# Two attentions in one form: heads in pairs on 64 partitions, weights turned by a diagonal

### Which function is being tuned?

```python
def block_attention(q, k, v, allowed, log_decay=None):
    """Softmax attention swept over Q_BLOCK query blocks; keys limited to [0, block end].
    q,k (B,H,S,dk), v (B,H,S,dv), log_decay (B,H,S) cumulative log forget gate or None."""
    seq = q.shape[2]
    scale = q.shape[-1] ** -0.5
    outs = []
    for i in range(seq // Q_BLOCK):
        q0, q1 = i * Q_BLOCK, (i + 1) * Q_BLOCK
        s = jnp.einsum('bhqd,bhkd->bhqk', q[:, :, q0:q1], k[:, :, :q1]).astype(jnp.float32) * scale
        if log_decay is not None:
            s = s + (log_decay[:, :, q0:q1, None] - log_decay[:, :, None, :q1])
        tq = jnp.arange(q0, q1)[:, None]
        tk = jnp.arange(q1)[None, :]
        s = jnp.where(allowed(tq, tk), s, -jnp.inf)
        p = jax.nn.softmax(s, axis=-1).astype(v.dtype)
        outs.append(jnp.einsum('bhqk,bhkd->bhqd', p, v[:, :, :q1]))
    return jnp.concatenate(outs, axis=2)

def forgetting_attention(p, forget_bias):
    q, k, v, f_logit = jnp.split(p, [GROUP_WIDTH, 2 * GROUP_WIDTH, 3 * GROUP_WIDTH], axis=-1)
    log_f = jax.nn.log_sigmoid((f_logit + forget_bias).astype(jnp.float32))
    cum = jnp.cumsum(log_f, axis=1).transpose(0, 2, 1)
    out = block_attention(split_heads(q, FOX_HEADS), split_heads(k, FOX_HEADS),
                          split_heads(v, FOX_HEADS), frame_causal, cum)
    return merge_heads(out)

def latent_attention(p, positions, q_norm, kv_norm, w_uq, w_ukv):
    bsz, seq, _ = p.shape
    c_q, c_kv, k_rope = jnp.split(p, [MLA_Q_LORA, MLA_Q_LORA + MLA_KV_LORA], axis=-1)
    q = (rms_norm(c_q, q_norm) @ w_uq).reshape(bsz, seq, MLA_HEADS, MLA_NOPE + MLA_ROPE)
    kv = (rms_norm(c_kv, kv_norm) @ w_ukv).reshape(bsz, seq, MLA_HEADS, MLA_NOPE + MLA_V)
    q_nope, q_rope = jnp.split(q, [MLA_NOPE], axis=-1)
    k_nope, v = jnp.split(kv, [MLA_NOPE], axis=-1)
    cos, sin = rotary_cos_sin(positions, MLA_ROPE)
    q_rope = apply_rotary(q_rope, cos[:, :, None, :], sin[:, :, None, :])
    k_rope = apply_rotary(k_rope, cos, sin)
    q = jnp.concatenate([q_nope, q_rope], axis=-1).transpose(0, 2, 1, 3)
    k = jnp.concatenate([k_nope, jnp.broadcast_to(k_rope[:, :, None, :], (bsz, seq, MLA_HEADS, MLA_ROPE))],
                        axis=-1).transpose(0, 2, 1, 3)
    out = block_attention(q, k, v.transpose(0, 2, 1, 3), chunk_causal)
    return merge_heads(out)

    for l in range(DEPTH):
        h = rms_norm(x, norm_mix[l])
        proj = h @ w_in[l]
...
        x = x + y @ w_out[l]
        h = rms_norm(x, norm_ffn[l])
        x = x + hierarchical_moe(...)
```

### What does the change do?

Both attentions now go through one function that takes heads in pairs. The latent attention's scores are made in two parts: the plain 64 dimensions of two heads on partitions 0 to 63 and 64 to 127, and then the rotated 32 dimensions, in groups of 32 partitions, one for each head and bank of scores, accumulated onto the plain part. For that `prepare_mla` writes each head's rotated queries twice and the rotated keys four times. Its mask is an fp32 row in SBUF, added as VectorE moves scores from PSUM to SBUF and takes the extreme of each row in one instruction. In both attentions the inverse of the row's sum no longer multiplies the row: it scales the identity into a diagonal, and the block is turned by an ordinary matmul with that diagonal instead of by a transpose. Where scores need one bank, successive pairs use the two banks in turn. The weights of the latent attention lie where the residual rows were, so these rows are read back from HBM in `join`, in eight parts, and each is waited for before its addition.

```diff
+def attend(nc, k, who, v, chunk0, loads=None):
+
+
+
+
+
+
+    rotated = who == "mla"
+    Q, K = (k.Qn, k.Kn) if rotated else (k.Qf, k.Kf)
     pairs = [(i, h) for i in range(T) for h in range(0, HEADS, 2)]
     N = len(pairs)
     with Stage(nc) as st:
-        scores, maxed, exped, inv, normed = st.sem("scores"), st.sem("maxed"), st.sem("exped"), st.sem("inv"), st.sem("normed")
+        scored = [[st.sem(f"scored{j}_{n}") for n in range(2)] for j in range(2)]
+        maxed, exped, inv, inverted = st.sem("maxed"), st.sem("exped"), st.sem("inv"), st.sem("inverted")
         p_turned, pt_act, pt_dve = st.sem("p_turned"), st.sem("pt_act"), st.sem("pt_dve")
-        out_ready, out_took = st.sem("out_ready"), st.sem("out_took")
-        probs = over_again(nc, "probs_fox", [P, 8, S], F32, k.x_end)
-        pT = st.sb("pT_fox", [P, 4, T, P])
-        nmax = st.sb("nmax_fox", [P, 4])
-        total = st.sb("total_fox", [P, 4])
+        out_ready, out_took, mask_set = st.sem("out_ready"), st.sem("out_took"), st.sem("mask_set")
+        probs = over_again(nc, f"probs_{who}", [P, 8, S], F32, k.x_end)
+        pT = st.sb(f"pT_{who}", [P, 4, T, P])
+        nmax = st.sb(f"nmax_{who}", [P, 4])
+        total = st.sb(f"total_{who}", [P, 4])
+        diag = st.sb(f"diag_{who}", [P, 4, P])
+        mask = st.sb("mask_row", [P, S]) if rotated else None
...
+        one_bank = sum(i < 4 for i, _ in pairs)
...
+        def bank(p, j, n):
+
+            return 2 * j + (p % 2 if p < one_bank else n)
+
         with nc.Block() as block:
+            if rotated:
+                @block.gpsimd
+                def _(pool):
+                    nc.gpsimd.memset(mask[:, 0:S - P], 0.0).then_inc(mask_set, 1)
+                    nc.gpsimd.tensor_copy(mask[:, S - P:], k.c("mask_mla")).then_inc(mask_set, 1)
+                    pool.wait_ge(mask_set, 2)
+
+            if loads:
+                @block.sync
+                def _(sp):
+                    loads(st, sp)
+
             @block.tensor
             def _(pe):
                 def score(p):
                     i, h = pairs[p]
-                    if p >= 1:
-                        pe.wait_ge(maxed, 2 * p)
+                    if p >= (2 if p < one_bank else 1):
+                        pe.wait_ge(maxed, 2 * (p - 1) if p < one_bank else 2 * p)
                     for n in range(0, i + 1, 4):
                         m = min(4, i + 1 - n)
                         for j in range(2):
                             half = slice(j * HD, (j + 1) * HD)
-                            nc.tensor.matmul(k.ps[:, 2 * j + n // 4, 0:m * P], k.Qf[half, h // 2, i * P:(i + 1) * P],
-                                             k.Kf[half, h // 2, n * P:(n + m) * P], start=True, stop=True)
+                            nc.tensor.matmul(k.ps[:, bank(p, j, n // 4), 0:m * P], Q[half, h // 2, i * P:(i + 1) * P],
+                                             K[half, h // 2, n * P:(n + m) * P], start=True, stop=not rotated)
+                    if rotated:
+                        for n in range(0, i + 1, 4):
+                            m = min(4, i + 1 - n)
+                            for j in range(2):
+                                group = slice(j * HD + n // 4 * ROPE, j * HD + (n // 4 + 1) * ROPE)
+                                nc.tensor.matmul(k.ps[:, bank(p, j, n // 4), 0:m * P], k.Qr[group, h // 2, i * P:(i + 1) * P],
+                                                 k.Kr[group, n * P:(n + m) * P], start=False, stop=True).then_inc(scored[j][n // 4], 1)
+                        return
                     for j in range(2):
-                        nc.tensor.matmul(k.ps[:, 2 * j + i // 4, (m - 1) * P:m * P], k.ident_b[:], k.mask_fox[:], start=False,
-                                         stop=True, skip_group_check=True).then_inc(scores, 1)
+                        nc.tensor.matmul(k.ps[:, bank(p, j, i // 4), (m - 1) * P:m * P], k.ident_b[:], k.mask_fox[:], start=False,
+                                         stop=True, skip_group_check=True).then_inc(scored[j][0], 1)
 
                 def turn(p):
                     for g in range(of_pair[p], of_pair[p + 1]):
                         u, b0, m = groups[g]
                         if b0 == 0:
-                            pe.wait_ge(normed, u + 1)
+                            pe.wait_ge(inverted, u + 1)
                         if g >= 2:
                             emptied(pe, g - 2)
                         for b in range(m):
-                            last = nc.tensor.transpose(k.ps[:, 4 + g % 2, b * P:(b + 1) * P],
-                                                       probs[:, u % 8, (b0 + b) * P:(b0 + b + 1) * P], k.c("ident"))
+                            last = nc.tensor.matmul(k.ps[:, 4 + g % 2, b * P:(b + 1) * P],
+                                                    probs[:, u % 8, (b0 + b) * P:(b0 + b + 1) * P], diag[:, u % 4, :],
+                                                    start=True, stop=True)
                         last.then_inc(p_turned, 1)
...
                 def take(u):
-                    i, h = pairs[u // 2]
-                    dve.wait_ge(scores, u + 1)
+                    p, j = u // 2, u % 2
+                    i, h = pairs[p]
+                    dve.wait_ge(scored[j][0], p + 1)
+                    if rotated and i >= 4:
+                        dve.wait_ge(scored[j][1], p + 1 - one_bank)
                     if u >= 8:
-                        dve.wait_ge(p_turned, of_pair[u // 2 - 3])
-                    src = k.ps[:, 2 * (u % 2):2 * (u % 2) + 2, :].rearrange("p b n -> p (b n)")[:, 0:keys(u)]
-                    nc.vector.tensor_tensor_reduce(probs[:, u % 8, 0:keys(u)], src, k.less[:, h + u % 2, 0:keys(u)], -1.0, 3.0e38,
+                        dve.wait_ge(p_turned, of_pair[p - 3])
+                    first = bank(p, j, 0)
+                    src = k.ps[:, first:first + 1 + i // 4, :].rearrange("p b n -> p (b n)")[:, 0:keys(u)]
+                    more = mask[:, S - keys(u):] if rotated else k.less[:, h + j, 0:keys(u)]
+                    nc.vector.tensor_tensor_reduce(probs[:, u % 8, 0:keys(u)], src, more, -1.0, 3.0e38,
                                                    ALU.add, ALU.min, nmax[:, u % 4:u % 4 + 1]).then_inc(maxed, 1)
 
-                def normalise(u):
+                def invert(u):
 
                     dve.wait_ge(exped, u + 1)
                     t = total[:, u % 4:u % 4 + 1]
                     nc.vector.reciprocal(t, t).then_inc(inv, 1)
                     dve.wait_ge(inv, u + 1)
-                    r = probs[:, u % 8, 0:keys(u)]
-                    nc.vector.tensor_scalar(r, r, t, None, ALU.mult).then_inc(normed, 1)
+                    if u >= 4:
+                        dve.wait_ge(p_turned, of_pair[u // 2 - 1])
+                    nc.vector.tensor_scalar(diag[:, u % 4, :], k.c("ident"), t, None, ALU.mult).then_inc(inverted, 1)
...
+def mla_loads(k, st, sp, l):
+
+    wo_in, gain_in = st.sem("wo_in"), st.sem("gain_in")
+    sp.dma_start(k.wo[:], k.w_out[bass.ds(l, 1)].rearrange("a (c p) n -> p (a c) n", p=P)).then_inc(wo_in, 16)
+    sp.dma_start(k.gain[:], bc(k.norm_ffn[bass.ds(l, 1), :], P, D)).then_inc(gain_in, 16)
+    sp.wait_ge(wo_in, 16)
+    sp.wait_ge(gain_in, 16)
...
-            for h in range(HEADS):
-                nc.tensor.transpose(k.ps[0:MLA_D, 6, h * P:(h + 1) * P], qn[:, t % 2, h, :], k.c("ident"))
-                last = nc.tensor.transpose(k.ps[0:MLA_D, 7, h * P:(h + 1) * P], kn[:, t % 2, h, :], k.c("ident"))
+            for n, (part, bank) in enumerate([(qn, 6)] * 4 + [(kn, 7)] * 3):
+                cols = slice(n % 4 * P, (n % 4 + 1) * P)
+                last = nc.tensor.transpose(k.ps[:, bank, cols], part[:, t % 2, cols], k.c("ident"))
             last.then_inc(qk_turned, 1)
...
-            nc.vector.tensor_tensor(qn[:, t % 2, :, HD:HD + HR], rot[:, 0, :, 0, :], rot[:, 1, :, 1, :], ALU.subtract)
-            nc.vector.tensor_tensor(qn[:, t % 2, :, HD + HR:], rot[:, 0, :, 1, :], rot[:, 1, :, 0, :], ALU.add)
-            nc.vector.tensor_copy(kn[:, t % 2, :, HD:],
-                                  bc(kr[:, t].rearrange("p i r -> p (i r)").unsqueeze(1), P, HEADS, ROPE)).then_inc(qk_ready, 1)
+
+            both = qn[:, t % 2, GW:].rearrange("p (h g i r) -> p h g i r", h=HEADS, g=2, i=2)
+            for i, op in enumerate((ALU.subtract, ALU.add)):
+                nc.vector.tensor_tensor(both[:, :, :, i, :], bc(rot[:, 0, :, i, :].unsqueeze(2), P, HEADS, 2, HR),
+                                        bc(rot[:, 1, :, 1 - i, :].unsqueeze(2), P, HEADS, 2, HR), op)
+            nc.vector.tensor_copy(kn[:, t % 2, GW:].rearrange("p (g r) -> p g r", g=4),
+                                  bc(kr[:, t].rearrange("p i r -> p (i r)").unsqueeze(1), P, 4, ROPE)).then_inc(qk_ready, 1)
...
-            nc.vector.tensor_copy(k.KT[0:MLA_D, :, t * P:(t + 1) * P],
```

(87 more changed lines are left out.)

2 lines of the change are left out of this document (removed).

### What did one profiled run look like?

One profiled execution on the slowest core, in us unless ns is written; L12 is line 12 of the kernel. 1 busy time (PEld: TensorE's weight loads), 2 busy tenths in 40 slices (PEclk: granted clock), 3 DMA queues, 4 the chain that ended last, 5 costly groups with the idle time before them and its releaser, 6 DMA issues. The chain is left out here.

```text
span 2118.9 us, 26981 instructions
## 1 busy us (share of the span) xinstructions
PE 1813.1 (86%) x10160; PEld 1457.6 (69%) x10168; DVE 1214.6 (57%) x1800; ACT 951.7 (45%) x1452; POOL 704.3 (33%) x384
## 2 busy tenths in 40 slices
PE   4999998788994999998279999887989849999970
PEld 4888976556883777777268899574668737777750
DVE  4431246766426788886464212775663278888855
ACT  4212345345212777775222122643552137777741
POOL 2000001300001899997110000031000029999953
PEclk9999999999995999999689999998899869999995
DMA  7111110040005899996541111000401179999936
GB/s 242 40 60 41 41 41 2 1 169 1 30 40 213 319 363 373 371 359 215 227 123 40 60 41 61 1 1 0 169 1 47 43 262 365 366 365 361 359 131 251
DMA packets 124223, 328.35 MB, mean 155 GB/s; under 512 B 31160, under 2 KB 54968, under 8 KB 121536
## 3 DMA queue, kind: packets, MB, share of 16 engines
q1 hardware_dynamic: 105376, 293.04, 37.9%
q0 software_dynamic: 18720, 33.60, 4.3%
HBM read 306.61 MB, written 54.56 MB: 170 GB/s over the span
## 5 line engine op out<-in xcount | busy, mean ns | idle before, releaser
L2108 DVE TENSOR_TENSOR w_low<-w_raw,w_high 128x2048 fp32r<-128x2048 f32 x130 | 376.3, 2927 | 117.7 <-ACT w_high L2034 117.6
L2034 ACT ACTIVATE w_high<-w_raw 128x2048 fp32r<-128x2048 f32 x192 | 362.8, 1914 | 52.8 <-DMA w_raw<-in_expert_w_up_dram 39.8
L1864 POOL TENSOR_TENSOR w_low<-w_raw,w_high 128x2048 fp32r<-128x2048 f32 x62 | 285.9, 4612 | 45.5 <-ACT w_high L2034 44.3
L1962 PE MATMUL banks<-w_high,xT_hi 128*128 128x512 f32 x512 | 215.4, 421 | 21.4 <-issue 14.9
L1232 POOL MEMSET Cg<- 128x512 f32 x2 | 1.0, 524 | 632.5 <-POOLq L163 632.5
L196 POOL TENSOR_SCALAR ssq<-ssq 128x1 f32<-128x1 f32 x56 | 17.8, 318 | 571.1 <-ACT over L1563 448.2
L1963 PE MATMUL banks<-w_high,xT_lo 128*128 128x512 f32 x512 | 205.0, 400 | 0.0
L1964 PE MATMUL banks<-w_low,xT_hi 128*128 128x512 f32 x512 | 204.4, 399 | 0.0
L475 PE MATMUL banks<-h_hi,w_hi 128*128 128x512 f32 x448 | 179.4, 400 | 10.6 <-DVE h_lo L598 8.0
L476 PE MATMUL banks<-h_lo,w_hi 128*128 128x512 f32 x448 | 177.4, 396 | 0.0
L477 PE MATMUL banks<-h_hi,w_lo 128*128 128x512 f32 x448 | 177.4, 396 | 0.0
(11 more groups left out here) (327 smaller groups left out, 4009.6 us busy)
## 6 DMA issues: line engine op xcount, KB each, us to landing
w_raw<-in_expert_w_gate_dram SPq DMA_DIRECT2D x128, 512.0 KB, 5.7
w_raw<-in_expert_w_up_dram SPq DMA_DIRECT2D x128, 512.0 KB, 14.0
w_raw<-in_expert_w_down_dram SPq DMA_DIRECT2D x64, 1024.0 KB, 16.1
w_ring<-in_w_in_dram SPq DMA_DIRECT2D x18, 1024.0 KB, 5.3
y_rows_in<-y_rows SPq DMA_DIRECT2D x16, 1024.0 KB, 9.2
x_saved<-x_res SPq DMA_DIRECT2D x16, 512.0 KB, 10.3
x_res<-x_saved SPq DMA_DIRECT2D x2, 4096.0 KB, 13.5
wo<-in_w_out_dram SPq DMA_DIRECT2D x2, 4096.0 KB, 23.3
```

What stands on the lines that cost most here:

```text
L1864: nc.gpsimd.tensor_tensor(low[:, n % RAW, :], raw[:, n % RAW, :], high[n % HIGH][:], ALU.subtract).then_inc(low_pool, 1)
L1962: nc.tensor.matmul(out, hi, w_hi[:, :, c, :], start=(part == 0 and c == 0), stop=False)
L2034: nc.scalar.activation(high[n % HIGH][:], raw[:, n % RAW, :], ACT.Copy).then_inc(high_set, 1)
L2108: nc.vector.tensor_tensor(low[:, n % RAW, :], raw[:, n % RAW, :], high[n % HIGH][:], ALU.subtract).then_inc(low_dve, 1)
```

### How long did it take before?

| | us |
|---|---|
| time, median of 3 runs | 2127.56 (2120.46 to 2128.98) |
| profiled execution, its own time | 2120.84 |
| span in the profile | 2118.9 |
| TensorE matmuls busy | 1813.1 (86%) |
| TensorE weight loads busy | 1457.6 (69%) |
| VectorE busy | 1214.6 (57%) |
| ScalarE busy | 951.7 (45%) |
| GpSimd busy | 704.3 (33%) |

### Did it help?

Change in run time: +3.0%.

| | before | after |
|---|---|---|
| time, median, us | 2126.35 (4 runs, 2120.46 to 2128.98) | 2190.64 (4 runs, 2185.03 to 2191.11) |
| profiled execution, span, us | 2118.9 | 2189.3 |
| TensorE matmuls busy, us (records) | 1813.1 (10160) | 1888.5 (10856) |
| VectorE busy, us | 1214.6 | 1182.2 |
| ScalarE busy, us | 951.7 | 955.6 |

The changed kernel takes 1.0297 times as long, with a 95% interval of 1.0284 to 1.0310: 64 us slower. A fourth run of the kernel before (2125.14 us) has moved its median from 2127.56 to 2126.35 us.

A forecast was written before the change was run, and what follows sets the result against it. TensorE was taken to set the pace in both attentions once rows are long. Two latent stages at +7 us and two forgetting ones at +10 us make +34 us, less 2 for eviction waits: 2160 us, range 2134 to 2184.

The forecast's parts named there:

- the diagonal: TensorE, both attentions: two records a block for a plain fp32 matmul, 0.11 us more a block, 16 us a stage, 64 us gross.
- VectorE's lighter load: Both attentions: VectorE loses the normalising pass but does not end the waits on long rows, so its saving is worth little.
- The short rows and the second bank of the forgetting attention: Forgetting attention: idle time in short rows and a free second bank swallow about 6 of 16 us, leaving +10 us.
- The latent attention gives back 9 us a stage: Latent attention: +0.9 us a pair on 6.1, 11 us a stage; the short rows return some 4 us, leaving +7 us.
- the deeper pipeline: Latent attention, short rows: deeper pipelining returns some 4 us a stage.
- the saving in the scores: Latent attention at six blocks: split scores make a pair of heads 0.4 us cheaper, while its turning grows by 1.3 us.
- 2 us less for waits on evictions that now hide: Final term of the sum: waits on evictions that now hide take 2 us off the +34 us.
- The strongest way to the other side: Turning: plain matmuls by the diagonal run at the transposes' pace, no 64 us gross, time near 2105 us; faster had 0.12.
- The return of the residual rows: In join: reading the residual rows back should hide, as the first add comes late; no cost priced.

### Why the forecast had the direction right and half the size

The change made the kernel 64 us slower (2126.35 to 2190.64 us); 32 us were forecast.

**The main cause is the diagonal.** An fp32 transpose leaves one record on TensorE for a block of 128 x 128, an ordinary fp32 matmul with the scaled identity leaves two, each of about 0.12 us, and TensorE is busy nearly all the time in both attentions (76.33 of 79.90 us and 96.62 of 100.10 us in the first layer). Over 576 blocks that is as much as the whole loss: with the transposes and the normalising pass put back into the changed kernel it took 2128.18 us, 1.0018 times the kernel before (0.9998 to 1.0037), and with the diagonal alone put into the kernel before that kernel took 2185.27 us, 59 us more. The forecast priced this step at 16 us in each of the four attention stages, 64 us gross. Between the changed kernel with the transposes and the one with the diagonal the stages show 15.0, 15.7, 14.7 and 15.7 us. This step was right, and so was the reading that VectorE's lighter load (32 us less over the kernel) is worth little: the stages grew by nearly the full price of the records.

**What failed is what the forecast took off again.** It let 32 of the 64 us come back, and nearly none did.

- *The short rows and the second bank of the forgetting attention swallow 6 of 16 us.* With the diagonal alone its stage grew by 14.3 us, from 67.9 to 82.2 us, so the idle time swallowed about 2 us. With everything of the change except the diagonal it took 64.9 us, 3.0 us less than before, but the half clock at its start was gone as well (6.8 us before, none then). By the half of it that would be worth 3.4 us. Two further runs, which change only the latent attention, had 3.4 us of half clock in the forgetting stage of one layer and none in the other, with the same instructions, and the stages differed by 1.0 and 1.1 us (79.9 to 78.9, 79.9 to 78.8); at that rate 6.8 us are worth about 2 us. So 1 us at most is left for the second bank. The stage grew by 11.9 us on average where 10 were forecast, a small miss, and the clock gave part of what the forecast had from idle time and bank.
- *The latent attention gives back 9 us a stage, 5 by its scores and 4 by the deeper pipeline, and so grows by 7 us.* This is the step that failed. The stage grew by 20.8 and 16.2 us, and this is most of the missing time. With everything of the change except the diagonal its stages took 84.4 and 82.2 us, against 79.3 and 81.7 us before: nothing came back. The runs show four things in its place. First, the saving in the scores, 0.4 us a pair of heads, was multiplied over all rows, and it is there only on long ones: scores and mask of a pair fell from 3.22 to 2.76 us at seven blocks, but at four blocks a pair went from about 2.04 to 2.12 us. (The forecast took 1.8 us for the plain part from a timeline that it read as six blocks and that shows scores of eight; at seven the plain part measured 1.70 and the rotated one 1.06 us, so its sum of 2.8 us a pair was near even so.) Second, turning two heads back to back through the two eviction banks brings waits for ScalarE into the latent stage: 2.3 us for 0.8 before, and 4.8 us with the transposes. At six turned blocks 0.39 us of such a wait stand within a pair, and turning itself grew by 1.69 us where 1.3 were priced; with that a pair rose from 6.10 to 7.72 us, 1.6 us where 0.9 were forecast. Third, the short rows had next to no idle time that a deeper pipeline could return: in the first 21.6 us of the latent stage of layer 1 of the kernel before TensorE is busy 20.6 us. Fourth, the clock.
- *The clock was left out of the forecast.* The preceding stage ends with a quiet stretch (TensorE busy 5.12 of 10 us; 5.05 of 10 before the change), and the granted clock falls to half, 1.2 GHz, in the changed kernel before the latent attention of layer 1 begins and in the kernel before just as it begins. Before the change 6.8 and 13.5 us of the two latent stages ran at half clock; after it 21.0 and 15.4 us, although TensorE was busy all the time, so by an estimate (half of the difference) the clock accounts for some 8 us of the 37 that the two stages grew. With the rotated matmuls of the first four query blocks on 64 partitions instead of 32, and the same instructions otherwise, the half clock within the two latent stages shrank from 21.0 and 15.4 us to 4.3 and 3.7 us and the kernel from 2190.64 to 2171.20 us. So the matmuls on 32 rows kept the clock down longer than the same ones on 64 rows do, at a price of 9.2 and 6.9 us (the values in these rows changed too, which was not tested apart). They are not the only thing that sets it: the kernel before, on 96 rows and with the same instructions in both layers, had 6.8 us in one and 13.5 us in the other, and without the rotated matmuls it was 9.5 and 7.2 us. How much of the 8 us is the change and how much such scatter between layers stays open. The Trainium skill ("TensorE: Matmul & The Clock Gate", Part 1) says that the array is gated to half rate by default and that activity releases it. The fall after the quiet stretch agrees. The profile's busy time did not tell when it was released here: two kernels with TensorE busy 22 of 22 us had clocks of 0.51 and 0.89 by their rows.
- *2 us less for waits on evictions that now hide.* As a net figure this came: in each forgetting stage TensorE's waits for evictions fell from 4.8 to 2.3 us, in each latent stage they rose from 0.8 to 2.3 us, over the four stages 2 us less. The rise was not in the forecast. With the transposes put back every one of the four stages has 4.8 us of them, so it is the longer turning by the diagonal that hides the rest.

In sum, the four stages grew by 60.7 us where 32 were forecast. The latent stages came out 23 us above it, some 8 us by the clock and some 15 us by savings that did not come, and the forgetting ones 4 us; the last 2 us were taken off beside the stages although these waits lie inside them. About 3.6 us of the difference of the medians lie outside the attention stages (9.7 us by the two profiled executions). Out there the traces scatter by as much: from the end of the first latent stage to the second forgetting one the six kernels show 808 to 815 us.

**The strongest way to the other side** in the forecast was that plain matmuls by the diagonal run at the transposes' pace. They do not: 288 records and 41.0 us in the latent stage against 144 records and 22.8 us before. Nor would 2105 us have come at the transposes' pace: with the transposes back in the changed kernel it took 2128.18 us, since the rest of the change saves nothing in sum.

**The return of the residual rows** was forecast to hide in the output projection, and it does. VectorE's first addition there still waits for TensorE, 17.7 us into the stage for 16.5 before, and the sixteen reads of the two layers land in 7.1 us each (median). The 1.2 us more go with 6.8 us of half clock at the start of that stage, for 3.4 before.

**The split on 64 and 32 partitions** packs matmuls side by side, at full clock: two heads on 64 rows took 1.70 us at seven blocks of scores where one head on 96 rows took 1.50 us, and the rotated groups, four of 32 rows, took 1.06 us where the plain part with as many records took 1.70. The Trainium skill ("TensorEngine Tiling (Array Packing)", section "When to Use Tiling") gives twofold row tiling for a contraction of 64 and fourfold for one of 32, and in direction the trace agrees. The rotated matmuls nevertheless cost an estimated 13.5 us a stage apart from the clock, since they come on top of a plain part that the 96-row form had in the same pass; and at four blocks, where only two groups of 32 rows have work, they took 1.06 us, as much as the plain part.

### What carries over to other kernels?

Where TensorE sets the pace, folding a row scale into the matrix that turns a block frees VectorE and costs TensorE a second matmul record a block in fp32: count the records of a transpose and of a plain matmul of the same shape in the trace first, and multiply by the blocks. When such a gross cost is certain and the savings against it are guesses about idle time, forecast close to the gross. Read a saving at a short row and at a long one before multiplying it over all: here it was 0.46 us a pair at seven blocks and none at four. And when matmuls are cut into strips of fewer rows just behind a quiet stretch, look at the granted clock there, because the busy share alone does not show what they cost.

### What did the runs show of the hardware?

- An fp32 transpose of 128 x 128 is one matmul record and one weight load (144 for 144 blocks); the plain fp32 matmul of the same shape is two of each (288), at the same 0.12 us from start to start: twice the cost. The table of terms in "TensorE: Matmul & The Clock Gate" of the Trainium skill calls the transpose mode four times faster for FP32. In this kernel it was two times, and the measurement decides.
- The latent stages with matmuls on 32 rows next to ones on 64 rows, TensorE busy 22 of their first 22 us, ran 21.0 and 15.4 us at half clock; with the same instructions on 64 rows 4.3 and 3.7 us. With only 64-row scores it was 9.5 and 7.2 us, and with scores on 96 rows 6.8 and 13.5 us, so where the half clock ends also moves for other reasons, which these runs do not separate.
- The half clock at the start of the forgetting stage comes and goes with the same instructions: 3.4 us in one layer and none in the other, twice, and the stage was 1.0 and 1.1 us longer with it. With the transposes put back there was none in either layer, in the kernel before 6.8 us in both.
